# Transposes of the probabilities inside the projection units, value products three slots behind the scores, and a new order of the last units

**Profiler page.** The page is one execution under the profiler, slowest core; times in us unless marked ns, Lnnn a source line. Parts: engine busy times, 40 slices in busy tenths (PEclk is TensorE's granted clock), DMA queues, the critical chain, the costliest instruction groups (busy, mean ns, idle before and its releaser), DMA issues.

```text
span 452.5 us, 6743 instructions
## 1 busy us (share of the span) xinstructions
PE 430.8 (95%) x2612; PEld 369.4 (82%) x2612; DVE 269.9 (60%) x534; ACT 126.5 (28%) x309; POOL 131.0 (29%) x102
## 2 busy tenths in 40 slices
PE   5699989999999999999999999999998999999993
PEld 2358978989999998879879988898956778888883
DVE  6536793411146676355774664676646887888875
ACT  3355532221110003344333433432463100000000
POOL 2546542201222220562234032222052333333300
PEclk9999999999999999999999999999999999999997
DMA  8999400607113210110101010120614022222231
GB/s 298 416 420 391 205 1 1 234 0 291 46 49 121 65 46 7 46 33 24 53 8 48 5 48 8 46 54 3 191 36 151 1 93 94 93 93 94 93 129 58
DMA packets 22545, 46.30 MB, mean 102 GB/s; under 512 B 11089, under 2 KB 13649, under 8 KB 21202
## 3 DMA queue, kind: packets, MB, share of 16 engines
q1 hardware_dynamic: 22514, 45.88, 28.6%
HBM read 40.61 MB, written 6.17 MB: 103 GB/s over the span
## 4 chain that ended last, share of the span: by engine, by line
PE 83%; DVE 8%; ACT 4%; issue 2%; DMA 2%; SPq 1%; POOL 1%; DVEq 0%; ACTq 0%
PE proj_ps L645 13%; PE proj_ps L647 13%; PE proj_ps L646 13%; PE proj_ps L781 8%; PE proj_ps L783 7%; PE proj_ps L782 7%; PE s_ps L539 2%; PE s_ps L681 2%; PE t_ps L710 2%; DMA wada<-w_ada 2%; PE proj_ps L608 2%; PE proj_ps L595 2%; ACT Pb L948 1%; PE t_ps L568 1%; PE proj_ps L596 1%
## 5 line engine op out<-in xcount | busy, mean ns | idle before, releaser
L645 PE MATMUL proj_ps<-h_hi,w_hi 128*128 128x384 f32 x384 | 132.9, 346 | 0.0
L647 PE MATMUL proj_ps<-h_hi,w_lo 128*128 128x384 f32 x384 | 129.1, 336 | 0.0
L646 PE MATMUL proj_ps<-h_lo,w_hi 128*128 128x384 f32 x384 | 129.1, 336 | 0.0
L1322 POOL TENSOR_TENSOR w_lo<-w_raw,w_hi 128x1024 fp32r<-128x1024 f32 x16 | 41.3, 2579 | 157.3 <-ACT w_hi L894 157.3
L645 PEld LDWEIGHTS proj_ps<-h_hi,w_hi 128*128 128x128 f32 x384 | 72.2, 188 | 4.2 <-issue 2.2
L646 PEld LDWEIGHTS proj_ps<-h_lo,w_hi 128*128 128x128 f32 x384 | 72.3, 188 | 0.9
L647 PEld LDWEIGHTS proj_ps<-h_hi,w_lo 128*128 128x128 f32 x384 | 72.2, 188 | 0.0
L781 PE MATMUL proj_ps<-wo_hi,m_hi 128*128 128x512 f32 (+1 forms) x152 | 58.6, 386 | 1.5 <-DVE mixed L1125 1.5
L783 PE MATMUL proj_ps<-wo_hi,m_lo 128*128 128x512 f32 (+1 forms) x152 | 58.4, 384 | 0.0
L782 PE MATMUL proj_ps<-wo_lo,m_hi 128*128 128x512 f32 (+1 forms) x152 | 58.4, 384 | 0.0
L1120 DVE SCALAR_TENSOR_TENSOR mixed<-th,proj_ps 128x384 f32<-128x384 f32 x24 | 13.3, 553 | 49.9 <-ACT th L908 49.9
(11 more groups left out here) (157 smaller groups left out, 611.6 us busy)
## 6 DMA issues: line engine op xcount, KB each, us to landing
w_raw<-w_in SPq DMA_DIRECT2D x18, 512.0 KB, 4.1
wada<-w_ada SPq DMA_DIRECT2D x8, 1024.0 KB, 17.4
xs<-x_all SPq DMA_DIRECT2D x9, 512.0 KB, 11.7
xf<-x_all SPq DMA_DIRECT2D x9, 512.0 KB, 4.1
wada_late<-w_ada SPq DMA_DIRECT2D x2, 2048.0 KB, 8.3
y_out<-yr SPq DMA_DIRECT2D x8, 512.0 KB, 2.9
wo_raw<-w_out SPq DMA_DIRECT2D x4, 512.0 KB, 3.3
wo_rest<-w_out SPq DMA_DIRECT2D x4, 512.0 KB, 8.8
```

Source lines behind the costliest of these rows:

```text
L645: pe.matmul(bank[:, 0:CW], w_hi[:, w, k, :], hi, start=(k == 0), stop=False)
L646: pe.matmul(bank[:, 0:CW], w_hi[:, w, k, :], lo, start=False, stop=False)
L647: mm = pe.matmul(bank[:, 0:CW], w_lo[:, w, k, :], hi, start=False, stop=(k == KT - 1))
L1322: pool.tensor_tensor(w_lo[:, b % 2], w_raw[:, b % RAW], w_hi[:, b % 2].bitcast(F32), ALU.subtract).then_inc(wlo_done, 1)
```

**Starting point.**

- time, median of 3: 455.32 us (454.21 to 456.14)
- profiled execution: time / span: 454.26 us / 452.5 us
- TensorE matmul busy: 430.8 us (95%)
- TensorE weight load busy: 369.4 us (82%)
- VectorE busy: 269.9 us (60%)
- ScalarE busy: 126.5 us (28%)
- GpSimd busy: 131.0 us (29%)
- chain that ended last: TensorE / VectorE / ScalarE: 83% / 8% / 4%
- granted clock of TensorE, mean: 0.991

**Reference program.**

```python
D_MODEL, SEQ, DEC_BATCH, DEC_SEQ, CHUNK, HEAD_DIM = 1024, 1024, 8, 16, 64, 64
...
def _front(x, c, pos, w_ada, b_ada, w_in):
    mod = jax.nn.silu(c) @ w_ada + b_ada
    shift, scale, gate = jnp.split(mod, 3, axis=-1)
    h = (_layer_norm(x) * (1.0 + scale[:, None, :].astype(jnp.float32))
         + shift[:, None, :].astype(jnp.float32)).astype(x.dtype)
    proj = h @ w_in
    cuts = np.cumsum([D_ATTN, D_KV, D_KV, D_ATTN, D_POOL])
    q, k, v, g_attn, u, g_pool = jnp.split(proj, cuts, axis=-1)
    ...
def _sink_attention(q, k, v, q_pos, k_pos, sinks):
    ...
    s = jnp.einsum('bnqhgd,bnkhd->bnhgqk', qg, k).astype(jnp.float32) * (HEAD_DIM ** -0.5)
    dc = (q_pos // CHUNK)[:, :, None] - (k_pos // CHUNK)[:, None, :]
    mask = (k_pos[:, None, :] >= 0) & (dc >= 0) & (dc <= WIN_CHUNKS)
    s = jnp.where(mask[None, :, None, None], s, NEG_INF)
    ...
    m = jnp.maximum(jnp.max(s, axis=-1, keepdims=True), sk)
    p = jnp.exp(s - m)
    p = (p / (jnp.sum(p, axis=-1, keepdims=True) + jnp.exp(sk - m))).astype(v.dtype)
    o = jnp.einsum('bnhgqk,bnkhd->bnqhgd', p, v)
    return o.reshape(B, N, Lq, D_ATTN)
...
def _pool_mix(u, hist, pos0, w_pool, pool_scale):
    ...
    for g, w in enumerate(POOL_WINDOWS):            # trailing means over 2, 4, 8, 16 rows
        ...
        outs.append(s / cnt[None, :, None])
    d = (jnp.concatenate(outs, axis=-1) - u.astype(jnp.float32)).reshape(B, L, N_POOL_GROUPS, POOL_GROUP)
    z = jnp.einsum('blgc,gcd->blgd', d, w_pool.astype(jnp.float32)).reshape(B, L, D_POOL)
    return (z * pool_scale.astype(jnp.float32)).astype(u.dtype)

def _back(x, o_attn, g_attn, o_pool, g_pool, gate, w_out, ln_g, ln_b):
    mixed = jnp.concatenate([o_attn * jax.nn.silu(g_attn), o_pool * jax.nn.silu(g_pool)], axis=-1)
    y = mixed @ w_out
    r = DN_ALPHA * x + gate[:, None, :] * y
    return (_layer_norm(r) * ln_g.astype(jnp.float32) + ln_b.astype(jnp.float32)).astype(x.dtype)
```

**Modification.**

- Slots: the value products of a step now come three slots behind its scores (there is one slot more, among the outputs), and the transposes leave the slots. The group of step s-2 is put inside the projection unit or output piece that precedes slot s, after its second slice of 8. The copies out of the transposes' bank move one slot back with them.
- The last units: before `u0c2, gp0c0, gp0c1, r00, r01, r10, r11, z0c0, gp0c2, z0c1, z0c2`, now `u0c2, gp0c0, gp0c1, z0c0, z0c1, r00, r01, gp0c2, r10, r11, z0c2`. The slot that followed gp0c1 (step 18) now follows z0c1.
- The low part of the output weights' slice 5 goes from VectorE to GpSimd; slices 1 and 2 are made after r01 and no more after gp0c0. The high parts 3 to 5 are made after r01 (before: r11), 6 and 7 after r11 (before: gp0c2). The first tile's high and low part of the mixed rows come after r01 (before: z0c0).

```diff
--- before.py
+++ after.py
@@ -89,10 +89,9 @@
                 units += [("z", GROUPS[s - 1], 1), ("z", GROUPS[s - 1], 2)]
         units += [("gp", g, c) for c in range(NCH - 1)]
         if s == 3:
-            units += [("r", row, half) for row in range(2) for half in range(2)]
-            units.append(("z", g, 0))
+            units += [("z", g, 0), ("z", g, 1), ("r", 0, 0), ("r", 0, 1)]
         units.append(("gp", g, NCH - 1))
-    units += [("z", GROUPS[3], c) for c in range(1, NCH)]
+    units += [("r", 1, 0), ("r", 1, 1), ("z", GROUPS[3], NCH - 1)]
     return units
 
 
@@ -132,7 +131,11 @@
 
 
 PLACES = [n for n in range(28, LAST_PROJ) if block_of(n) is not None] + [NU - 1] + [NU + m for m in range(1, 2 * TILES)]
-SLOTS = {PLACES[4 * s // 3]: [s] for s in range(NSTEP + 2)}
+SLOTS = {PLACES[4 * s // 3]: [s] for s in range(NSTEP + 3)}
+SLOTS[unit_index("z", GROUPS[3], 1)] = SLOTS.pop(unit_index("gp", GROUPS[3], 1))
+
+TRANSPOSED_IN = {max(m for m in range(n + 1) if block_of(m) is not None) if n < NU else n: s[0] - 2 for n, s in SLOTS.items() if 2 <= s[0] < NSTEP + 2}
+T_SLICE = 1
 
 
 
@@ -175,7 +178,7 @@
 OUTPUTS = [(t, 512 * half, 512) for t in range(TILES) for half in range(2)]
 OUTPUTS[-1:] = [(TILES - 1, 512, 256), (TILES - 1, 768, 256)]
 
-POOL_WO = (3, 4)
+POOL_WO = (3, 4, 5)
 
 
 def wo_low_count(k):
@@ -189,9 +192,9 @@
     return sum(keys_of(s)[1] > 0 for s in range(i + 1))
 
 
-WO_HIGH_AFTER = {unit_index("gp", GROUPS[3], 0): range(0, 3), unit_index("r", 1, 1): range(3, 6), LAST_PROJ: range(6, KT)}
-WO_LOW_AFTER = {unit_index("gp", GROUPS[3], 0): (0, 1, 2), unit_index("r", 1, 1): (5,), NU - 1: (6, 7)}
-assert max(WO_HIGH_AFTER) == LAST_PROJ and 3 * KT * CW == KT * TOK and 3 * D == KT * CW
+WO_HIGH_AFTER = {unit_index("gp", GROUPS[3], 0): range(0, 3), unit_index("r", 0, 1): range(3, 6), unit_index("r", 1, 1): range(6, KT)}
+WO_LOW_AFTER = {unit_index("gp", GROUPS[3], 0): (0,), unit_index("r", 0, 1): (1, 2), NU - 1: (6, 7)}
+assert max(WO_HIGH_AFTER) > LAST_PROJ and 3 * KT * CW == KT * TOK and 3 * D == KT * CW
 
 
 def hybrid_step(nc, x_all, cT_d, bT_d, w_ada, w_in, w_out, w_pool, pscale_d, sinkp_d, sinks_d, kcT, vc, kc_tail, vc_tail,
@@ -641,6 +644,8 @@
                     if n == FIRST_UNIT[b]:
                         weights_ready(b)
                     for k in range(KT):
+                        if k == T_SLICE + 1 and n in TRANSPOSED_IN:
+                            p_transposes(TRANSPOSED_IN[n])
                         hi, lo = h_hi[:, c, k, :], h_lo[:, c, k, :]
                         pe.matmul(bank[:, 0:CW], w_hi[:, w, k, :], hi, start=(k == 0), stop=False)
                         pe.matmul(bank[:, 0:CW], w_hi[:, w, k, :], lo, start=False, stop=False)
@@ -765,10 +770,8 @@
                 mm.then_inc(pv_done, 1)
 
             def slot(i):
-                if 0 <= i - 2 < NSTEP:
-                    values(i - 2)
-                if 0 <= i - 1 < NSTEP:
-                    p_transposes(i - 1)
+                if 0 <= i - 3 < NSTEP:
+                    values(i - 3)
                 if i < NSTEP:
                     scores(i)
 
@@ -843,6 +846,8 @@
                 pe.wait_ge(whi_done, NBLK + k + 1)
                 pe.wait_ge(wlo_done if k in POOL_WO else wlo_v, wo_low_count(k))
                 output((0, 1), k)
+                if k == T_SLICE and NU + 1 in TRANSPOSED_IN:
+                    p_transposes(TRANSPOSED_IN[NU + 1])
             for i in SLOTS.get(NU + 1, []):
                 slot(i)
             for m in range(2, len(OUTPUTS)):
@@ -856,6 +861,8 @@
                     pe.wait_ge(g_done, m - 2)
                 for k in range(KT):
                     output((m,), k)
+                    if k == T_SLICE and NU + m in TRANSPOSED_IN:
+                        p_transposes(TRANSPOSED_IN[NU + m])
                 for i in SLOTS.get(NU + m, []):
                     slot(i)
 
@@ -927,12 +934,12 @@
                     act.activation(gateB[:, j, 512 * c:512 * (c + 1)], proj_ps[:, n % 3, :], ACT.Copy).then_inc(act_free, 1)
 
             def slot(i):
-                if 0 <= i - 1 < NSTEP:
-                    k1, _ = keys_of(i - 1)
-                    w = 512 if i - 1 < NQ else 256
-                    act.wait_ge(t_done, i)
-                    if i >= 2:
-                        act.wait_ge(pv_done, i - 1)
+                if 0 <= i - 2 < NSTEP:
+                    k1, _ = keys_of(i - 2)
+                    w = 512 if i - 2 < NQ else 256
+                    act.wait_ge(t_done, i - 1)
+                    if i >= 3:
+                        act.wait_ge(pv_done, i - 2)
                     act.activation(PT1[0:k1, 0:w], t_ps[0:k1, 0, 0:w], ACT.Copy).then_inc(pt1_done, 1)
                 if i < NSTEP:
                     act.wait_ge(max_done, i + 1)
@@ -1000,7 +1007,7 @@
 
                 if b is not None and LAST_UNIT[b] == n and b + 2 < NBLK:
                     w_high(b + 2)
-                if UNITS[n] == ("z", GROUPS[3], 0):
+                if UNITS[n] == ("r", 0, 1):
                     mixed_high(0)
                 for k in WO_HIGH_AFTER.get(n, []):
                     wo_high(k)
@@ -1164,17 +1171,17 @@
                     last.then_inc(mix_done, 1)
 
             def slot(i):
-                if 0 <= i - 2 < NSTEP:
-                    mix(i - 2)
-                if 0 <= i - 1 < NSTEP and keys_of(i - 1)[1]:
-                    k2 = keys_of(i - 1)[1]
-                    w = 512 if i - 1 < NQ else 256
-                    if i - 1 >= NQ:
+                if 0 <= i - 3 < NSTEP:
+                    mix(i - 3)
+                if 0 <= i - 2 < NSTEP and keys_of(i - 2)[1]:
+                    k2 = keys_of(i - 2)[1]
+                    w = 512 if i - 2 < NQ else 256
+                    if i - 2 >= NQ:
                         k2 = P
-                    dve.wait_ge(t_done, i)
-                    if i >= 2:
-                        dve.wait_ge(pv_done, i - 1)
-                    if packed(i - 1):
+                    dve.wait_ge(t_done, i - 1)
+                    if i >= 3:
+                        dve.wait_ge(pv_done, i - 2)
+                    if packed(i - 2):
                         dve.tensor_copy(PT2[0:QB, 0:256], t_ps[0:QB, 1, 0:256])
                         dve.tensor_copy(PT3[QB:P, :], t_ps[QB:P, 1, 0:256]).then_inc(pt2_done, 1)
                     else:
```

**After the run.** The edit cost 0.83% of the run time.

| | before | changed |
|---|---|---|
| time, median | 455.28 us (452.48 to 456.37) | 458.69 us (456.07 to 461.02) |
| ratio, 95% interval | | 1.0083 (1.0057 to 1.0108) |
| span of the profiled execution | 452.5 us | 456.7 us |
| TensorE matmul busy | 430.8 us | 430.6 us |

The account below looks back on a forecast made before the run. TensorE was taken as the bound, busy 95% of the span at full clock. Waits -2.3 and -0.9 us plus switches +2.2 us gave -1.0 us, about 454.3 us, range 451.8 to 457.0, no change likeliest at 0.46.

Parts of the forecast that it names:

- the waits at the join go: Join of projections and outputs: 1.5 us before the first output product and 0.8 us before row broadcasts vanish, 2.3 us gained.
- Nothing on the clock: Wherever the change acts: TensorE taken as busy for 95% of the span at full clock; no term for a lower clock.
- a transposition group inside a unit pays two switches: Inside units: 0.10 + 0.11 = 0.21 us per group, 4.2 us for 20 groups; 2 to 2.5 us after the slots' saving.
- the transposes' waits of 0.9 us in the slots go: Slots: transposes come one slot later, long after their probabilities are ready, so 0.9 us of waiting goes.
- The strongest way to the other side: Transposes about 2 us after the slot: late VectorE copies stall several units 0.5 to 1 us each; 458 us; slower 0.19.

Follow-up runs that it names:

- The join's part alone: Kernel before, with only the new order of last pool products and broadcasts and the moved output weights' parts; slots as before: 458.81 us, ratio 1.0079.
- the slots' part alone: Changed kernel with last units, low and high parts back in the old order, keeping transposes inside units and output pieces, values three slots behind: 456.96 us, ratio 1.0045.

**Why the prediction was wrong.**

It forecast 454.3 us, 451.8 to 457.0, most likely no difference; the changed kernel takes 458.69 us, 0.83% more than before (1.0057 to 1.0108). The main cause is at the join of projections and outputs. Two low parts of the output weights (what the high part leaves of the fp32 value), made by VectorE, were put where GpSimd makes three of its own. They take 3.4 us each there and 1.2 us alone. The evacuation of the last gate unit stands behind them, TensorE waited 4.1 us for it, and then ran some 5 us of work at a granted clock of 0.50. With GpSimd held back until VectorE had finished, and nothing else changed, the kernel took 455.35 us: the stall and the low clock were gone. The second cause is among the outputs: TensorE waited twice 1.6 us for VectorE's copy of transposes; with VectorE's part of an attention step put ahead of its work on the output piece the kernel took 455.82 us. With both edits it took 451.95 us, ratio 0.9922 (0.9893 to 0.9952): the rest of the change is a gain.

The steps, one by one:

- *That the waits at the join go, since the pool products and broadcasts lie apart and VectorE has one low part there in place of three.* This is the step that failed. The old waits, 1.5 and 0.8 us, did go, and a new one of 4.1 us came. The prediction counted how many low parts remain after the last group's first gate unit and did not follow where two of the others went: between the broadcasts and the evacuation of the last gate unit. And it took them at the length that they have when GpSimd is idle. The trace of before had a sign of this, though a smaller one. The first row is three low parts of VectorE's with GpSimd idle, 1.2 us each. The other two are one low part of VectorE's that took 1.63 us, and GpSimd's that started 0.5 us after it and took 3.34 us, where the one ahead of it took 2.40:

```profile
324.09 3.49 DVE L1205 TENSOR_TENSOR wo_lo<-wo_raw,wo_hi 128x1024 fp32r<-128x1024 f32 x3
...
335.52 1.63 DVE L1205 TENSOR_TENSOR wo_lo<-wo_rest,wo_hi 128x1024 fp32r<-128x1024 f32 x1 [4.29 <-ACT wo_hi L954]
...
336.03 3.34 POOL L1385 TENSOR_TENSOR wo_lo<-wo_rest,wo_hi 128x1024 fp32r<-128x1024 f32 x1
```

- *Nothing on the clock: the prediction took TensorE at full clock throughout.* The granted clock fell from 1.00 to 0.50 after the 4.1 us of idle time. From the start of the last pool product to that of the fifth output product the changed kernel takes 342.25 - 337.03 = 5.22 us, and 336.62 - 333.71 = 2.91 us with GpSimd held back: 2.3 us for the clock. So this stall of 4.1 us cost more than half as much again.
- *That a transposition group inside a unit pays two switches, 0.21 us, 4.2 us in all for 20 groups, 2 to 2.5 net of what the slots save.* Wrong in sign. A group of six takes 0.81 us in a slot and 0.66 us inside a unit. The 18 groups in units give 2.2 to 2.7 us back, at 0.12 us each by the long stretch or 0.15 by the single group. The step into the group costs nothing visible (0.18 us between the starts, 0.17 inside a unit), although the step into the value products does (0.27 us). The prediction took the cost of going to the value products and back from the scores for that of going to the transposes and back. With the units' transposes put back into the slots the ratio was 1.0122, not smaller than the 1.0083 with them inside.
- *That the transposes' waits of 0.9 us in the slots go.* They went, and one of 0.85 us came inside a unit, for a copy that VectorE made behind a pooling mean.
- *The strongest way to the other side: the transposes need copies that VectorE makes late, 458 us.* The mechanism was right and was given too little weight: it stands at one place in the units, 0.85 us, and at two among the outputs, 3.2 us, where the copies came behind the normalisation of a tile. That its time is near the measured one is luck: its price rested on 4.2 us of switches that do not exist, and it did not hold the stall at the join. The margin was smaller, too: a group starts 200.13 - 198.98 = 1.15 us after its unit's first product, not about 2 us after the slot.

The sum closes on the two profiled executions. They reach the first slot within 0.03 us of each other, and their spans differ by 4.2 us. Waits that came are 4.1 + 1.6 + 1.6 + 0.85 us and the clock 2.3 us, in all 10.5 us. Waits that went are 1.5 + 0.8 + 0.3 us at the join and 0.9 + 0.3 us in the slots, and the transposes gave 2.2 to 2.7 us, in all 6.0 to 6.5 us. That leaves 4.0 to 4.5 us.

What stays open: how much of the loss belongs to each part of the change when made alone. The join's part alone gave 1.0079 (1.0035 to 1.0122), the slots' part alone 1.0045 (1.0021 to 1.0070). In the profile of the latter 1.5 us are a lower clock behind a wait of 2.1 us; how often its other executions had that is not shown.

**What to carry to other kernels.**

When work is shared out between VectorE and GpSimd, price each piece with what the other engine does at that moment, and look at which evacuation stands behind it in VectorE's order. Where TensorE is the limit, a wait costs its length and can cost a stretch at half clock behind it: 2.3 us behind one of 4.1 us, 1.5 us behind one of 2.1 us. So it is worth looking at the granted clock behind each wait. The transposes here cost less inside a stream of large products than between other small ones, as long as what they wait for was ready; the copies that they wait for belong ahead of long work in their engine's order, which here took the changed kernel from 458.69 to 455.82 us.

**What the runs showed of the hardware.**

- VectorE and GpSimd, each with two operands in SBUF, 128x1024, hold each other up: VectorE's low part takes 1.22 us alone and 3.37 to 3.42 us beside GpSimd's, GpSimd's takes 2.4 us alone and 3.3 us. In the changed kernel GpSimd's first part runs from 329.65 to 332.13 us; VectorE's starts at 329.80 us and ends at 333.2 us, 1.1 us after it. So the rows look as if the two take turns and do not share. The Trainium skill names the contention in "SBUF — State Buffer", section "Who interferes with whom": "A DVE instruction with two SBUF inputs contends with a GpSimd instruction that reads SBUF". These rows agree, and so do the tile's normalisation (3.30 us beside GpSimd, 1.28 us alone).
- The granted clock was 0.50 after 4.1 us without work, and stayed there for about 5 us of work; a wait of 2.1 us could go either way: in the kernel with GpSimd held back the clock stayed at 1.00 behind it, in the kernel with the slots' part alone the products ran at half speed for some 3.3 us, from 1.5 us after it on. The Trainium skill names the levels 1.2 and 2.4 GHz in "TensorE: Matmul & The Clock Gate", section "What's actually happening"; the 0.50 is the lower of them.
- A group of six 128x128 fp32 transposes goes into a stream of 384-column products for 0.66 us, 0.11 us each, with no visible cost beyond that at its ends; between value products and scores it takes 0.81 us.
